# Two expert layers that open with six experts in a row, and an overflow table made beside the barrier

## The chip, the cores and the metric

The kernel runs on 8 cores of one Trainium2 chip. Each core computes 2,048 positions of one of two sequences and exchanges nothing with the others while it runs. The metric is the device time of the slowest core in microseconds (us); lower is better.

## What is computed

Each core computes its part of a two-layer decoder trunk with a width of 1024:

```python
h = h + short_conv_mixer(rms_norm(h), w_in, conv_w, w_out)      # layer 0
h = h + hierarchical_moe(rms_norm(h))                           # 32 experts, top 2
k, v = shared_kv(h)
h = h + sliding_window_attention(rms_norm(h), ..., k, v)        # layer 1
h = h + hierarchical_moe(rms_norm(h))
out = rms_norm(h)[:, N_META:]

# hierarchical_moe: top-1 of 4 groups, then top-2 of the 8 experts in it
for e in range(N_EXPERTS):                                      # D_EXPERT = 256
    hdn = silu(t @ w_gate[e]) * (t @ w_up[e])
    out = out + (hdn * combine[:, e:e + 1]) @ w_down[e]
```

The weights of one expert are 768 x 1024 numbers, 1.5 MB in bf16 and 3 MB in the f32 of the input.

## The kernel before

There are five phases with a barrier between them: `phase_conv`, `phase_moe(0)`, `phase_stream` (attention), `phase_moe(1)`, `phase_final`. Every engine has its own program, and semaphores with names (`S("down")`) order them. `S(x)` waits count upward; a DMA adds 16 when it has landed.

**Dispatch.** In `phase_conv` and `phase_stream` each finished tile of 256 positions (two blocks of 128 rows) is routed. `dispatch_dve` finds the two experts of each position and their slots, and `rows_pe` turns a block into rows, `rows_act` copies it into a row buffer `xr`, and `dispatch_pool` scatters that buffer twice (once for each chosen expert) into the table `xs` in HBM. There are two row buffers, so `rows_act` waits for the scatter of the block two before. PE's matmuls for the places (L333, L336) wait for `rows_act`.

**Slots.** Expert e has 160 rows of its own. Rows beyond that go to an overflow area, which is read in blocks of 128 rows. How many blocks there are is not known when the program is built, so it holds the most that there can be: 33 in layer 0 and 31 in layer 1. `overflow_dve` builds a table that gives each overflow block j its rows (`o_rx`) and its expert's weight rows (`o_rw`). Blocks that no expert needs get indices out of bounds; their gathers move next to nothing, but PE computes them all the same.

**Expert layers.** `SEQS[l]` is the order of units: "m" e is expert e, "o" j is overflow block j. Before, they alternate from the start: m0 m1 o0 o1 m2 o2 m3 o3 ... in layer 0 and m0 m1 o0 m2 o1 ... in layer 1. PE handles unit k with `GU_pe(k + 1)` (gate and up, L902), `XT_pe(k + 2)` (turning the rows, L865) and `DN_pe(k)` (down, L925), in that order. Whether L902 reads `sb_xT` or `sb_xU` tells an expert from an overflow block.

Weights stand in four places. `arena[0..2]` belongs to the experts, turn by turn: when expert i is done (`down`), the weights of i + 3 are fetched into its place. In layer 0 the even experts come directly from f32 by POOL's queue with a cast (`load_w`, L490), and the odd ones from 3 on come from a bf16 copy that POOL had made in the phase before, by SP's queue (`load_copied`, L496). In layer 1 all are copies. `arena[3]` and `wov` belong to the overflow blocks in turn: `load_wo(j + 2)` (L127, a gather on POOL's queue) is issued when block j is done. POOL's DMAs are taken from one queue in the order of their issue:

```python
if kind == "m":
    if i + 3 < NE and i + 3 not in COPIED[l]:
        pool.wait_ge(S("down"), G0 + k + 1)
        load_w(l, i + 3)
else:
    if i + 2 < J:
        load_wo(i + 2)
```

**Between the phases.** `overflow_dve` stands at the end of DVE's program of a dispatch phase, ahead of DVE's drain in the barrier. After the barrier POOL clears the five `xo` buffers, `arena[3]` and `wov`, then issues the first five row gathers and two weight gathers, and only then goes into its loop over the units.

## Time and profile before

| | us |
|---|---|
| median of 3 runs | 1986.07 (1983.62 to 1994.37) |
| the profiled execution | 1993.08 |
| its span on the slowest core, core 1 | 1991.6 |
| spans of the eight cores | 1940.1 to 1991.6 |
| PE, DVE, ACT, POOL busy on core 1 | 1311.3, 867.2, 751.0, 638.3 |

The profile is one execution, recorded on all cores; where nothing else is said, rows are those of core 1. Its phases there are: conv to 498 us, expert layer 0 to 909, attention to 1548, expert layer 1 to 1890, final norm to the end. No engine is busy all the time, so the sum of an engine's busy time bounds nothing: what a change is worth is read from the waits of the stage in which it lies. In rows of the timeline, the bracket at the end holds the idle time of the engine ahead of the row and what ended it.

### The profile page before, as it was taken

How to read it: one execution, taken by the hardware profiler on the slowest of the kernel's cores; microseconds unless marked ns; L12 is line 12 of the kernel's file. 1: busy time of each engine (PE TensorE's matmuls, PEld its weight loads, DVE VectorE, ACT ScalarE, POOL GpSimd, SP SyncE). 2: the span in 40 equal slices, each digit the busy share in tenths (PEclk: the TensorE clock that was granted, in tenths of full speed). 3: DMA queues.
4: the chain of work that ended last, by engine and by line, in shares of the span. 5: the costliest groups of instructions: out<-in, count | busy, mean ns of one | idle time of the engine just before them, and what ended most of it. 6: DMA issues, size and time to landing. Idle time of an engine off the chain costs nothing.

```text
span 1991.6 us, 34010 instructions; the slowest of 8 cores (1940.1 to 1991.6 us)
## 1 busy us (share of the span) xinstructions
PE 1311.3 (66%) x11490; PEld 995.2 (50%) x11490; DVE 867.2 (44%) x2149; ACT 751.0 (38%) x1197; POOL 638.3 (32%) x654
## 2 busy tenths in 40 slices
PE   3885888882377767771445676777742588888643
PEld 2774777762255545560222454555432465666432
DVE  1565565556122212221235477787635123222267
ACT  2443343331133323331335564666511133333343
POOL 3000111111432323212555545545101533332177
PEclk9888888885689989886677888888665799999855
DMA  9998555655478969866999999999993388887495
GB/s 165 274 197 112 89 91 91 96 95 118 114 200 217 236 174 235 215 182 140 161 136 139 139 136 145 138 131 126 127 154 122 127 260 265 258 259 260 131 311 196
DMA packets 97037, 336.56 MB, mean 169 GB/s; under 512 B 34960, under 2 KB 45584, under 8 KB 85780
## 3 DMA queue, kind: packets, MB, share of 16 engines
q0 software_dynamic: 54736, 188.52, 57.5%
q1 hardware_dynamic: 42132, 145.86, 22.3%
q8 instruction: 97, 1.59, 0.4%
q14 instruction: 72, 0.59, 0.1%
HBM read 539.40 MB, written 185.60 MB: 364 GB/s over the span
## 4 chain that ended last, share of the span: by engine, by line
PE 30%; DMA 29%; DVE 12%; issue 10%; POOL 7%; ACT 5%; another core or an unknown queue 4%; POOLq 1%; DVEq 1%; ACTq 0%
PE psb L902 11%; DMA xs<-sb_xr,sb_slot 9%; DMA sb_y<-ys,sb_slot 8%; PE psb L582 5%; DMA sb_arena<-wcat,sb_o_rw 4%; DMA sb_wov<-wcat,sb_o_rw 4%; PE psb L318 3%; PE psb L925 2%; DMA sb_arena<-w_in 2%; PE psb L594 2%; POOL sb_y L127 2%; PE psb L1240 2%; PE psb L865 1%; POOLq L237 1%
## 5 line engine op out<-in xcount | busy, mean ns | idle before, releaser
L1008 DVE TENSOR_TENSOR sb_hd<-psb,sb_sil 128x320 bf16<-128x320 f32 (+1 forms) x128 | 58.6, 458 | 509.9 <-PE psb L902 278.2
L582 PE MATMUL psb<-sb_xnA,sb_arena 128*128 128x256 bf16 (+1 forms) x1728 | 210.5, 288 | 23.0 <-DMA sb_arena<-w_in 19.7
L582 PEld LDWEIGHTS psb<-sb_xnA,sb_arena 128*128 128x128 bf16 x1728 | 176.5, 108 | 50.8 <-issue 25.3
L131 POOL DMA_INDIRECT xs<-sb_xr,sb_slot x66 | 75.2, 1140 | 392.3 <-DVE sb_slot L422 349.7
L902 PE MATMUL psb<-sb_xT,sb_arena 128*128 128x160 bf16 x2048 | 155.8, 235 | 63.3 <-ACT sb_xT L948 52.4
L902 PEld LDWEIGHTS psb<-sb_xT,sb_arena 128*128 128x128 bf16 x2048 | 144.3, 99 | 91.3 <-issue 91.3
L925 PE MATMUL psb<-sb_arena,sb_hd 128*128 128x512 bf16 (+1 forms) x640 | 167.1, 392 | 2.7 <-issue 1.4
L127 POOL DMA_INDIRECT sb_xo<-xs,sb_o_rx x64 | 65.9, 1030 | 302.9 <-PE psb L865 290.1
L948 ACT ACTIVATE sb_xT<-psb 128x1024 bf16<-128x1024 bf16 x64 | 65.5, 1024 | 196.7 <-PE psb L865 111.8
L957 ACT ACTIVATE sb_sil<-psb 128x320 f32<-128x320 f32 (+1 forms) x128 | 52.6, 411 | 170.4 <-PE psb L902 164.2
L971 ACT ACTIVATE sb_yo<-psb 128x1024 f32<-128x1024 f32 x64 | 65.5, 1024 | 123.5 <-PE psb L925 123.5
L902 PE MATMUL psb<-sb_xU,sb_arena 128*128 128x128 bf16 x1024 | 71.2, 234 | 52.0 <-DMA sb_arena<-wcat,sb_o_rw 43.9
L902 PE MATMUL psb<-sb_xU,sb_wov 128*128 128x128 bf16 x1024 | 71.7, 235 | 48.6 <-DMA sb_wov<-wcat,sb_o_rw 29.3
L1301 PE MATMUL psb<-sb_ident_sb,sb_y 128*128 128x128 f32 x136 | 27.8, 341 | 114.9 <-DVE sb_y L1490 113.0
L902 PEld LDWEIGHTS psb<-sb_xU,sb_arena 128*128 128x128 bf16 x1024 | 66.1, 106 | 67.0 <-issue 67.0
L902 PEld LDWEIGHTS psb<-sb_xU,sb_wov 128*128 128x128 bf16 x1024 | 66.7, 106 | 63.6 <-issue 63.6
L127 POOL DMA_INDIRECT sb_y<-ys,sb_slot x66 | 71.5, 1084 | 63.4 <-PE psb L1301 24.2
L925 PEld LDWEIGHTS psb<-sb_arena,sb_hd 128*128 128x128 bf16 (+1 forms) x640 | 54.9, 100 | 72.9 <-issue 37.5
L705 DVE TENSOR_TENSOR sb_u<-psb,sb_gcs 128x256 f32<-128x256 f32 (+1 forms) x72 | 29.4, 409 | 141.3 <-PE psb L582 110.6
L303 ACT ACTIVATE sb_xr<-psb 128x1024 bf16<-128x1024 bf16 x33 | 33.8, 1024 | 142.2 <-DMA xs<-sb_xr,sb_slot 95.2
L1017 DVE COPY sb_ym<-psb 128x1024 f32<-128x1024 f32 x64 | 77.8, 1216 | 17.3 <-PE psb L925 17.1
L967 ACT ACTIVATE sb_yh<-psb 32x1024 f32<-32x1024 f32 x64 | 64.2, 1003 | 46.6 <-PE psb L925 25.0
(212 smaller groups left out, 2923.6 us busy)
## 6 DMA issues: line engine op xcount, KB each, us to landing
wb<-wcat POOLq DMA_DIRECT2D x47, 1536.0 KB, 35.1
sb_arena<-wb SPq DMA_DIRECT2D x47, 1536.0 KB
ys<-sb_ym SPq DMA_DIRECT2D x64, 512.0 KB
sb_arena<-wcat POOLq DMA_DIRECT2D x17, 1536.0 KB
sb_xg<-xs SPq DMA_DIRECT2D x64, 256.0 KB
xs<-sb_zrow POOLq DMA_DIRECT2D x1, 10240.0 KB, 113.8
sb_h<-xT POOLq DMA_DIRECT2D x8, 1024.0 KB, 64.2
ys<-sb_yh SPq DMA_DIRECT2D x64, 128.0 KB
```

The lines of the kernel that those rows point to most:

```text
L127: return nc.gpsimd.indirect_dma_start(out=out, out_offset=None, in_=src, in_offset=bass.IndirectOffsetOnAxis(ap=idx, axis=0), bounds_check ...
L131: return nc.gpsimd.indirect_dma_start(out=dst, out_offset=bass.IndirectOffsetOnAxis(ap=idx, axis=0), in_=src, in_offset=None, bounds_check ...
L318: mm = nc.tensor.matmul(ps[:, 3584 + 64 * b:3584 + 64 * b + 36], lhsT=B["x32"][:, c, 128 * b:128 * b + 128], rhs=B["wr"][:, c, :], start=( ...
L582: mm = nc.tensor.matmul(ph(bank, half, n), lhsT=wcol(j, c, part), rhs=xn[ti % 2][:, c, :n], start=(c == 0), stop=(c == NCH - 1))
L902: mm = nc.tensor.matmul(ps[:, bank * 512 + f * n:bank * 512 + (f + 1) * n], lhsT=w_[:, col:col + 128], rhs=x_[:, c, 0:n], start=(c == 0), ...
L925: mm = nc.tensor.matmul(ps[0:b - a, (bank + half) * 512:(bank + half + 1) * 512], lhsT=hd[G % 2][:, f, a:b], rhs=w_[:, col:col + 512], sta ...
L948: nc.scalar.activation(out=xT[gm(l, i) % 5][:, :, 0:128], in_=ps[:, (n % 2) * 512:(n % 2) * 512 + 512].bitcast(BF16).rearrange("p (c x) -> ...
L957: nc.scalar.activation(out=sil[G % 2][:, :, 0:n], in_=ps[:, 1024:1024 + 2 * n].rearrange("p (f x) -> p f x", f=2), func=AF.Silu).then_inc( ...
L967: nc.scalar.activation(out=yh[g % 2][:], in_=ps[0:T2, 3072:4096], func=AF.Copy).then_inc(S("y67"), 1)
L971: nc.scalar.activation(out=yo[g % 2][:], in_=ps[:, 3072:4096], func=AF.Copy).then_inc(S("y67"), 1)
L1008: nc.vector.tensor_tensor(out=hd[G % 2][:, :, 0:n], in0=ps[:, 1536:1536 + 2 * n].rearrange("p (f x) -> p f x", f=2), in1=sil[G % 2][:, :, ...
L1017: nc.vector.tensor_copy(out=ym[g % 2][:], in_=ps[:, 2048:3072]).then_inc(S("ymc"), 1)
```

## The change

Five things are changed.

1. `SEQS` puts no overflow block among the experts until seven of them (m0 to m6) are in the sequence; the 33 and 31 blocks are spread over the remaining 25 experts. Since there are more blocks than experts left, some of them stand in pairs. In layer 0 the pairs are o0 o1 (behind m6), o4 o5, o9 o10, o14 o15, o18 o19, o23 o24 and o28 o29; before, there were o0 o1 and o16 o17. In layer 1 they are o0 o1, o6 o7, o12 o13, o18 o19 and o24 o25; before, there was none.
2. `overflow_dve` is issued behind DVE's drain, inside the barrier, so the barrier doesn't wait for the table.
3. `arena[3]` is cleared by DVE behind the table, no longer by POOL.
4. POOL issues the first gathers for the overflow blocks when its loop comes to k == 2.
5. Layer 0's dispatch has four row buffers instead of two, and the scatters are counted on four semaphores.

```diff
+ALONE = 6
+NXR = [4, 2]
...
         def sc_count(q, blocks):
-            return 32 * len([b for b in range(blocks) if b % 2 == q])
+            return 32 * len([b for b in range(blocks) if b % 4 == q])
...
                 seq.append(("m", e))
-                want = (e * NOV[l] + NE - 2) // (NE - 1) if e else 0
+                late = e - ALONE + 1
+                want = (late * NOV[l] + NE - ALONE - 1) // (NE - ALONE) if late > 0 else 0
...
             nc.vector.drain().then_inc(S("bar"), 1)
+            if table is not None:
+                overflow_dve(table)
             nc.gpsimd.drain().then_inc(S("bar"), 1)
...
-            q = bb % 2
+            old = bb - NXR[l]
             act.wait_ge(S("rowsT"), bb + 1)
-            act.wait_ge(S("sc%d" % q), sc_count(q, bb))
+            act.wait_ge(S("sc%d" % (old % 4)), sc_count(old % 4, old + 1))
...
-            V(nc.vector.tensor_copy(out=o_rw[l][:], in_=O["ri"]))
+            nc.vector.tensor_copy(out=o_rw[l][:], in_=O["ri"]).then_inc(S("table"), 1)
+            dve.wait_ge(S("table"), 2 * l + 1)
+            nc.vector.memset(arena[:, 3, :], 0.0).then_inc(S("table"), 1)
...
-                    nc.gpsimd.memset(arena[:, 3, :], 0.0)
                     nc.gpsimd.memset(wov[:], 0.0).then_inc(S("cleared"), 1)
-                    pool.wait_ge(S("cleared"), l + 1)
-                    for j in range(5):
-                        load_xo(j)
-                    for j in range(2):
-                        load_wo(j)
                     for k in range(K):
+                        if k == 2:
+                            pool.wait_ge(S("cleared"), l + 1)
+                            pool.wait_ge(S("table"), 2 * l + 2)
+                            for j in range(5):
+                                load_xo(j)
+                            for j in range(2):
+                                load_wo(j)
```

On PE, at the start of expert layer 0, this stands before (turning of rows L865, gate and up L902, down L925):

```order
L865 MATMUL psb<-sb_identb,sb_xg 128x128 x16
L902 MATMUL psb<-sb_xT,sb_arena 128x160 x64
L865 MATMUL psb<-sb_identb,sb_xo 128x128 x8
L925 MATMUL psb<-sb_arena,sb_hd 128x512 x4
L925 MATMUL psb<-sb_arena,sb_hd 32x512 x4
L902 MATMUL psb<-sb_xU,sb_arena 128x128 x32
```

and this now (the lines are 871, 908 and 931 there):

```order
L871 MATMUL psb<-sb_identb,sb_xg 128x128 x16
L908 MATMUL psb<-sb_xT,sb_arena 128x160 x64
L871 MATMUL psb<-sb_identb,sb_xg 128x128 x8
L931 MATMUL psb<-sb_arena,sb_hd 128x512 x4
L931 MATMUL psb<-sb_arena,sb_hd 32x512 x4
L908 MATMUL psb<-sb_xT,sb_arena 128x160 x32
```

The third unit was an overflow block (`sb_xo`, `sb_xU`) and is expert 2 now.

On POOL, at the same place, before:

```order
L830 MEMSET sb_xo 128x1024 x5
L831 MEMSET sb_arena 128x6144
L832 MEMSET sb_wov 128x6144
L127 DMA sb_xo<-xs,sb_o_rx 128x1024 x5
L127 DMA sb_arena<-wcat,sb_o_rw 128x6144
L127 DMA sb_wov<-wcat,sb_o_rw 128x6144
L127 DMA sb_xo<-xs,sb_o_rx 128x1024 x2
L490 DMA sb_arena<-wcat 128x6144
```

and now:

```order
L835 MEMSET sb_xo 128x1024 x5
L836 MEMSET sb_wov 128x6144
L499 DMA sb_arena<-wcat 128x6144
L129 DMA sb_xo<-xs,sb_o_rx 128x1024 x5
L129 DMA sb_arena<-wcat,sb_o_rw 128x6144
L129 DMA sb_wov<-wcat,sb_o_rw 128x6144
L499 DMA sb_arena<-wcat 128x6144
L129 DMA sb_xo<-xs,sb_o_rx 128x1024
L499 DMA sb_arena<-wcat 128x6144
```

A memset is gone, and the load of expert 4's weights (L499) stands ahead of the gathers for the blocks.

On POOL around a pair, before (m15, o15, m16, o16, o17, m17; L131 writes a block's result to `ys`):

```order
L490 DMA sb_arena<-wcat 128x6144
L127 DMA sb_xo<-xs,sb_o_rx 128x1024
L127 DMA sb_wov<-wcat,sb_o_rw 128x6144
L131 DMA ys<-sb_yo,sb_o_rx 37888x1024
L127 DMA sb_xo<-xs,sb_o_rx 128x1024
L127 DMA sb_arena<-wcat,sb_o_rw 128x6144
L131 DMA ys<-sb_yo,sb_o_rx 37888x1024
L127 DMA sb_xo<-xs,sb_o_rx 128x1024
L127 DMA sb_wov<-wcat,sb_o_rw 128x6144
L131 DMA ys<-sb_yo,sb_o_rx 37888x1024
L490 DMA sb_arena<-wcat 128x6144
```

Three blocks' gathers stand between two direct loads (L490), where elsewhere there are two. Now the same stands at m9, o4, o5, m10, o6, m11, and at each later pair:

```order
L499 DMA sb_arena<-wcat 128x6144
L129 DMA sb_arena<-wcat,sb_o_rw 128x6144
L133 DMA ys<-sb_yo,sb_o_rx 37888x1024
L129 DMA sb_xo<-xs,sb_o_rx 128x1024
L129 DMA sb_wov<-wcat,sb_o_rw 128x6144
L133 DMA ys<-sb_yo,sb_o_rx 37888x1024
L129 DMA sb_xo<-xs,sb_o_rx 128x1024
L129 DMA sb_arena<-wcat,sb_o_rw 128x6144
L133 DMA ys<-sb_yo,sb_o_rx 37888x1024
L499 DMA sb_arena<-wcat 128x6144
```

## Rows read from the trace of the kernel before

**Rows 1.** The page: the chain that ended last, by engine.
```profile
PE 30%; DMA 29%; DVE 12%; issue 10%; POOL 7%; ACT 5%; another core or an unknown queue 4%; POOLq 1%; DVEq 1%; ACTq 0%
```

**Rows 2.** Spans of two cores.
```profile
core 1: 1991.6 us, clock 0.813
...
core 4: 1969.5 us, clock 0.804
```

**Rows 3.** Timeline (start, duration, engine, line): row buffers in `phase_conv`, second and last tile.
```profile
179.53 1.02 ACT L303 ACTIVATE sb_xr<-psb 128x1024 bf16<-128x1024 bf16 x1 [19.31 <-DMA xs<-sb_xr,sb_slot]
...
180.81 0.18 PE L333 MATMUL psb<-sb_r_selb,sb_triu 128*128 128x32 bf16 x1 [14.77 <-ACT sb_xr L303]
...
473.19 1.02 ACT L303 ACTIVATE sb_xr<-psb 128x1024 bf16<-128x1024 bf16 x1 [4.69 <-DMA xs<-sb_xr,sb_slot]
...
476.88 0.18 PE L333 MATMUL psb<-sb_r_selb,sb_triu 128*128 128x32 bf16 x1 [1.51 <-ACT sb_xr L303]
```

**Rows 4.** Timeline: end of `phase_conv` and opening of expert layer 0.
```profile
482.52 0.17 DVE L422 CAST sb_slot<-sb_r_sf 128x4 int32<-128x4 f32 x1
...
497.48 0.18 DVE L479 CAST sb_o_rw<-sb_arena 128x33 int32<-128x33 f32 x1
...
497.90 4.51 POOL L830 MEMSET sb_xo<- 128x1024 bf16 x5 [8.46 <-DVEq L236]
...
504.07 2.67 PE L902 MATMUL psb<-sb_xT,sb_arena 128*128 128x160 bf16 x32
...
540.35 3.57 PE L902 MATMUL psb<-sb_xU,sb_arena 128*128 128x128 bf16 x32 [19.72 <-DMA sb_arena<-wcat,sb_o_rw]
```

**Rows 5.** Groups of DVE by line: busy us, mean ns.
```profile
L694 DVE MEMSET sb_zrow<- 128x1024 bf16 x1 | 0.9, 912 | 3.7 <-DMA sb_cw<-cw 3.7
```

**Rows 6.** Timeline of core 4: gate and up of o0 and o1, layer 0.
```profile
533.31 3.57 PE L902 MATMUL psb<-sb_xU,sb_arena 128*128 128x128 bf16 x32 [12.67 <-DMA sb_arena<-wcat,sb_o_rw]
...
546.05 3.57 PE L902 MATMUL psb<-sb_xU,sb_wov 128*128 128x128 bf16 x32 [6.81 <-DMA sb_wov<-wcat,sb_o_rw]
```

**Rows 7.** Timeline: expert 7's gate and up, layer 0.
```profile
610.96 2.37 PE L902 MATMUL psb<-sb_xT,sb_arena 128*128 128x160 bf16 x32 [1.38 <-ACT sb_xT L948]
```

**Rows 8.** Timeline: four of POOL's direct loads, and the pair o16 o17, layer 0.
```profile
577.18 0.57 POOL L490 DMA_DIRECT2D sb_arena<-wcat  x1 [2.51 <-PE psb L925]
...
688.94 0.57 POOL L490 DMA_DIRECT2D sb_arena<-wcat  x1 [5.07 <-PE psb L925]
...
715.20 0.57 POOL L490 DMA_DIRECT2D sb_arena<-wcat  x1 [10.15 <-PE psb L925]
...
719.49 1.00 POOL L127 DMA_INDIRECT sb_wov<-wcat,sb_o_rw  x1 [0.27 <-issue]
...
733.67 3.43 PE L902 MATMUL psb<-sb_xU,sb_wov 128*128 128x128 bf16 x32 [10.89 <-DMA sb_wov<-wcat,sb_o_rw]
...
748.50 0.57 POOL L490 DMA_DIRECT2D sb_arena<-wcat  x1 [1.93 <-PE psb L925]
```

**Rows 9.** DMA issues of core 6, three stretches: KB each, median us to landing.
```profile
sb_arena<-wcat POOLq DMA_DIRECT2D x12, 1536.0 KB, 15.0
...
sb_arena<-wb SPq DMA_DIRECT2D x1, 1536.0 KB, 7.5
...
sb_arena<-wb,sb_o_rw POOLq DMA_INDIRECT x11, 6.2
```

**Rows 10.** Stretches: busy us of PE, PEld, DVE, ACT, POOL; clock; DMA share; GB/s.
```profile
606.00:706.00 100.00, 74.46 (x836) 55.86 (x833) 25.65 (x44) 34.51 (x46) 31.73 (x34) 0.97 0.93 235
...
1600.00:1700.00 100.00, 82.49 (x958) 61.86 (x956) 28.80 (x52) 38.03 (x51) 30.85 (x31) 0.98 0.86 261
```

**Rows 11.** Timeline: expert layer 1, opening, o5's gather and gate, expert 7.
```profile
1553.77 3.43 PE L902 MATMUL psb<-sb_xT,sb_arena 128*128 128x160 bf16 x32
...
1579.32 3.57 PE L902 MATMUL psb<-sb_xU,sb_wov 128*128 128x128 bf16 x32 [9.30 <-DMA sb_wov<-wb,sb_o_rw]
...
1619.80 0.99 POOL L127 DMA_INDIRECT sb_arena<-wb,sb_o_rw  x1 [0.27 <-issue]
...
1628.40 1.95 PE L902 MATMUL psb<-sb_xU,sb_arena 128*128 128x128 bf16 x32 [0.28 <-DVE sb_xU L991]
...
1633.99 2.37 PE L902 MATMUL psb<-sb_xT,sb_arena 128*128 128x160 bf16 x32 [1.37 <-ACT sb_xT L948]
```

More of the change, by code:

```diff
@@ L227, in build_program, with barrier @@
         nbar = [0]
-        def barrier(waits):
+        def barrier(waits, table=None):
             nbar[0] += 1
@@ L263, in dispatch_buffers @@
             B["xnb"] = sb(stack, "xnb", [128, NCH, TW], BF16)
-            B["xr"] = [sb(stack, "xr%d" % i, [128, D], BF16) for i in range(2)]
+            B["xr"] = [sb(stack, "xr%d" % i, [128, D], BF16) for i in range(NXR[l])]
             for k, w in (("lg", 36), ("gmax", 1), ("gm", 4), ("gsh", 4), ("gsum", 1), ("em", 32), ("sel1", 32),
@@ L299, in rows_act @@
             bb = blk_id(l, d) + b
-            q = bb % 2
+            old = bb - NXR[l]
             act.wait_ge(S("rowsT"), bb + 1)
-            act.wait_ge(S("sc%d" % q), sc_count(q, bb))
-            nc.scalar.activation(out=B["xr"][q][:], in_=ps[:, 3584:4096].bitcast(BF16), func=AF.Copy).then_inc(S("xr"), 1)
+            act.wait_ge(S("sc%d" % (old % 4)), sc_count(old % 4, old + 1))
+            nc.scalar.activation(out=B["xr"][bb % NXR[l]][:], in_=ps[:, 3584:4096].bitcast(BF16), func=AF.Copy).then_inc(S("xr"), 1)
         def dispatch_pe(l, d, i, B):
@@ L428, in dispatch_pool @@
                 bb = blk_id(l, d) + b
-                q = bb % 2
                 pool.wait_ge(S("slot"), tile_id(l, d) + 1)
@@ L434, in dispatch_pool, with overflow_dve @@
                 for k in range(2):
-                    scatter(xs[:], slot[l][:, blk_of(l, d) + b, k:k + 1], B["xr"][q][:].bitcast(U16), NSLOT - 1).then_inc(S("sc%d" % q), 16)
-        def overflow_dve(l, le, lc):
+                    scatter(xs[:], slot[l][:, blk_of(l, d) + b, k:k + 1], B["xr"][bb % NXR[l]][:].bitcast(U16), NSLOT - 1).then_inc(S("sc%d" % (bb % 4)), 16)
+        def overflow_dve(l):
             J = NOV[l]
-            room = flat[:, 18432:20480].bitcast(F32)
+            room = arena[:, 3, :].bitcast(F32)
+            le, lc = room[:, 800:800 + 32 * J], room[:, 800 + 32 * J:800 + 64 * J]
             O, at = {}, 512
@@ L736, in conv_dve @@
                     dve.wait_ge(S("uhalo"), NS)
-                    J = NOV[0]
-                    overflow_dve(0, B["x32"].rearrange("p c x -> p (c x)")[:, 0:32 * J], u[:].rearrange("p c x -> p (c x)")[:, 0:32 * J])
                 conv_sp()
@@ L744, in phase_conv @@
                 conv_dve()
-                barrier([("sc%d" % q, sc_count(q, NKB)) for q in range(2)])
+                barrier([("sc%d" % q, sc_count(q, NKB)) for q in range(4)], 0)
                 retire(("jgate", "jval", "gcs", "gbs", "u", "uhalo", "tap0", "tap1", "tap2", "ymul", "wo", "hadd", "xnA"), NS)
+                retire(("ssA", "lnA", "rsA"), NT0)
         def phase_moe(l):
@@ L789, in moe_sp @@
                 def moe_sp():
-                    for q in range(2):
+                    for q in range(4):
                         sp.wait_ge(S("sc%d" % q), sc_count(q, NKB + 16 * l))
@@ L794, in moe_sp @@
                     for k in range(K):
-                        if k + 2 < K and seq[k + 2][0] == "m" and seq[k + 2][1] + 3 < NE:
-                            load_x(seq[k + 2][1] + 3)
-                        elif k == 0:
-                            for kk in (0, 1):
-                                if seq[kk][0] == "m":
-                                    load_x(seq[kk][1] + 3)
+                        for kk in (0, 1, 2) if k == 0 else (k + 2,):
+                            if kk < K and seq[kk][0] == "m" and seq[kk][1] + 3 < NE:
+                                load_x(seq[kk][1] + 3)
                         kind, i = seq[k]
@@ L826, in moe_pool @@
                 def moe_pool():
-                    for q in range(2):
+                    for q in range(4):
                         pool.wait_ge(S("sc%d" % q), sc_count(q, NKB + 16 * l))
@@ L1506, in phase_stream @@
                 stream_dve()
-                barrier([("sc%d" % q, sc_count(q, NKB + 16)) for q in range(2)])
+                barrier([("sc%d" % q, sc_count(q, NKB + 16)) for q in range(4)], 1)
         def phase_final():
```

2 lines of the change are left out of this document (removed).

## The prediction

> **What bounds the kernel now.** I read the chain that ended last, then the waits of the four places that the change touches, then the traffic there. The chain gives PE 30% and DMA 29% of the span [rows 1]: no engine is the bound, a stage is as long as its waits. So I price each edit in its own stage on core 1, the slowest of the eight [rows 2], and look at core 4 for a core that differs. The profiled execution took 1993.08 us for a span of 1991.6. The median of the runs is 1986.07, 7.0 less, so I make the sum on the span and take the same difference from 1986.
>
> **Row buffers.** In the second tile ACT waits 19.3 us for the scatter of the block two before, and PE stands 14.8 of them ahead of L333 [rows 3]. With four buffers the block needs the scatter of the block four before; in this tile there is none. What was hidden behind ACT is small (DVE's selection and PE's other matmuls of that step go on), so I take PE's 14.8. The last tile has the same wait, 4.7 us on ACT, of which PE shows 1.5 directly [rows 3]; the selection of DVE it must also wait for allows about 3. Sum: **-18** (bounds -15 and -20). The stages behind it move as a whole, and the weight copies are paced by PE, not by this wait.
>
> **Table and clearing beside the barrier.** The last slots are cast at 482.7 and the table ends at 497.7, 15.0 later; POOL is let go at 497.9, by DVE's drain, and expert 0's gate starts at 504.1, 21.4 after the slots [rows 4]. Now the barrier waits for the scatters alone, which end some microseconds earlier. But DVE itself still has the table ahead of it and then the memset of 6144 bf16 columns. The trace has no such memset on DVE; the nearest row is 912 ns for 1024 columns [rows 5], so 6144 take 5.2 to 5.5 us. DVE is free 15.0 + 0.1 + 5.3 = 20.4 after the slots, then copies the first turned rows (0.9) and PE turns expert 1's rows (1.0): gate at 22.4. The barrier's gain is eaten by DVE: **+1** (bounds -4, if the memset is nearly free, and +10, below). In layer 1 the first gate starts at 1553.8 [rows 11] and waits for the scatters, not for the table, so nothing there: 0.
>
> By the Trainium skill (VectorE: DVE Perf Modes, "Zero memsets can be issued as uint32 (trn2)") a zero memset takes a cycle per element of 4 bytes if it is issued so; half the row's time, 2.7 us, would make this term -1.6 instead of +1. The row was a zero memset of bf16 itself, and I go by it.
>
> **The opening of layer 0.** Before, expert 7's gate starts at 611.0, 106.9 after expert 0's [rows 4, 7]; PE stood 19.7 of it for the weights of o0 [rows 4]. On core 1 that gather is a real one; on core 4 both first blocks are real, waits of 12.7 and 6.8, the starts 12.7 apart, 3.6 of that PE's own: some 9 us of queue for a real gather [rows 6]. Now: a unit takes 5.0 (eleven from o0 to m7 of layer 1, 1579.3 to 1634.0 [rows 11]). Experts 0 to 2 have their weights already; the first place comes free at about 9.5. From there it is DMA that paces. A direct and a copied load with all traffic of two experts go through a cycle of 22.4 us (five between the loads at 577.2 and 688.9 [rows 8]) at a DMA share of 0.93 [rows 10]: 20.8 of DMA. Up to expert 6 it needs two such, and on this core the real gather: 9.5 + 1 + 41.6 + 9 = 61. Then the units m6, o0, o1, whose weights have landed, at about 4 each: expert 7 at 73. That has seven experts and two blocks behind it, before it was seven experts and seven blocks: **-34** for what stands ahead of expert 7, and five blocks more remain behind it. (Bounds: 60 if the latencies of a quiet queue hold, 7.5 for a copied load [rows 9]; 82 if all nine units run like the alternating ones.)
>
> **The pairs of layer 0.** Behind expert 7 there was one pair and now there are six. A pair leaves the second block's gather one unit less to land in, and it queues behind a direct load that takes 15.0 us to land [rows 9]. The trace shows the price once: at o16 o17 the gather is issued at 719.5, four us after a direct load, PE waits 10.9 for it, and the cycle from 715.2 to 748.5 takes 33.3 instead of 22.4: +11 [rows 8]. What comes after the pair is not visibly shorter. Three of the new pairs stand behind an even expert, as this one, and three behind an odd one; there the wait moves to the block behind the pair, by my count of places in the queue a little less, 8 to 9. Five more at 9: **+45** (bounds 20, if a pair costs only the 4 us of its block on PE, and 55).
>
> **The opening of layer 1.** Expert 7 is at 80.2 [rows 11]. Now: 9.5 + 1 + 7.5 for expert 3's weights on a quiet queue [rows 9], then three experts at DMA's pace. Two units of 5.0 at a share of 0.86 [rows 10] are 8.5 of DMA: 18 + 26 + 12 for the three units = 56. **-25** (bounds -30 and -18).
>
> **The pairs of layer 1.** There are four behind expert 7, and before there was none. A normal block has 8.6 us from the issue of its gather (1619.8) to its gate (1628.4) [rows 11], and the gather lands in 6.2 [rows 9]: no wait. In a pair it has one unit less, about 4: a wait of 2 to 3, and 1 to 2 more at the block behind. With the block's own 4 us that is 8. After a pair the traffic is behind by less, and the waits of 1.4 for turned rows [rows 11] may shrink: 7. **+28** (bounds 16 and 36).
>
> **Sum.** -18 + 1 - 34 + 45 - 25 + 28 = -3. The span of core 1 comes to 1989, the median to **1983**. The two openings win 59, and the pairs, which are the same blocks at a worse place, take 73 back; what stays is the conv stage. Core 4 has two real gathers, its opening wins 9 less: 1969.5 - 18 + 21 + 3 = 1976 on this sum, so core 1 stays the slowest, though not by much.
>
> **Rivals.**
> - *The pairs are cheap* (chance 0.20). A pair costs only its 4 us on PE: 20 + 16 in place of 73, a sum of -40, 1946; half of it gives 1965. For it: the traffic per expert is the same as before, and with more blocks per expert DMA has more air. Against it: rows 8 show the wait with DMA far from full behind it; it is latency in a queue.
> - *The pairs cost more than that, and it gets slower* (0.20). Everything but the pairs sums to -76. From 76 on the pairs decide: at 13 in layer 0 and 9 in layer 1 they cost 101, and the time is 1986 + 25 = 2011; at 12 and 8 it is 2002. The place is L902's wait for `sb_o_rw` gathers behind every direct load. For it: the pair of rows 8 cost 11 in a stretch where no opening had drawn the loads together. Against it: it would have to be more than the one case shown.
> - *The buffers only move the wait* (0.07). The scatters' landing at 179.5 could also hold what follows on POOL's queue. Then conv wins 0 to 3: 1998.
> - *The table is held by POOL's memsets* (0.05). Two tiny casts at the end of the table would stand behind memsets of 0.9 and 5.2 us that now run beside it. Price up to 10, in layer 0 alone: 1992. The Trainium skill (SBUF — State Buffer, "Who interferes with whom") says that a copy or cast of DVE in a 2-port mode and a GpSimd instruction block each other for the whole instruction. No row before has the two side by side.
> - *The sum as it stands* (0.48): 1983, with a range of its own of 1970 to 1997.
>
> **How the numbers follow.** 0.5%, 10 us, is about what a measurement of this kernel can tell from no change. Below 1976: the cheap pairs and a quarter of the likeliest, 0.32. Above 1996: the dear pairs, most of the buffers' rival and a little of the likeliest, 0.26. Between: 0.42. The range of 1950 to 2004 leaves out half of the cheap pairs' stretch and the dear ones' upper half.
>
> **What would show it.** Row buffers: no ACT wait for `xs` scatters in the second tile. Table: DVE's memset of about 5 us, and expert 0's gate 22 us after the last slots. Openings: expert 7's gate 73 and 56 us after expert 0's. Pairs: direct loads 31 to 33 us apart around each pair in layer 0, 22 to 23 elsewhere; in layer 1, waits of L902 for gathers at each pair and nowhere else. I am wrong if the cycle around a pair isn't longer by more than 5, if an opening takes as long as before, or if another core with real blocks becomes slowest.

## The result and the profile after

The changed kernel takes 2026.18 us (median of ten runs) where the kernel before takes 1992.54 beside it (ten runs). The ratio, which leaves out executions in the chip's slower state, is **1.016 [1.012, 1.020]**: it is slower, by less than 2%. Run once more, on another chip, it had 1.013 [1.010, 1.017]. I had forecast 1983, with 2004 as the upper end. The profiled execution took 2016.33 us.

The spans of the cores (first row core 0, now the slowest; answers to [rows 2]):

```profile
core 0: 2013.9 us, clock 0.809
core 1: 1997.4 us, clock 0.820
...
core 4: 1996.4 us, clock 0.802
core 5: 1973.6 us, clock 0.808
```

The chain that ended last, by engine ([rows 1]), has more PE and hardly less DMA:

```profile
PE 35%; DMA 27%; DVE 14%; issue 10%; ACT 5%; POOL 4%; another core or an unknown queue 3%; POOLq 1%; DVEq 1%; ACTq 0%; SPq 0%
```

**Conv and the start of layer 0**, timeline of core 1 (start, duration, engine, line). The first row is the second tile's row buffer, the rest is the end of the phase:

```profile
164.22 1.02 ACT L310 ACTIVATE sb_xr<-psb 128x1024 bf16<-128x1024 bf16 x1 [3.30 <-PE psb L350]
...
464.92 0.17 DVE L429 CAST sb_slot<-sb_r_sf 128x4 int32<-128x4 f32 x1
...
477.64 0.88 DVE L478 TENSOR_SCALAR sb_arena<-sb_arena 128x33 f32<-128x33 f32 x1
478.63 0.20 DVE L479 SCALAR_TENSOR_TENSOR sb_arena<-sb_arena 128x33 f32<-128x33 f32 x1
...
480.49 0.82 DVE L485 TENSOR_SCALAR sb_arena<-sb_arena,sb_cst_sb 128x33 f32<-128x33 f32 x1
481.41 0.82 DVE L486 CAST sb_o_rw<-sb_arena 128x33 int32<-128x33 f32 x1
483.65 5.18 DVE L488 MEMSET sb_arena<- 128x6144 bf16 x1 [1.42 <-issue]
...
477.54 4.66 POOL L835 MEMSET sb_xo<- 128x1024 bf16 x5 [6.93 <-POOLq L244]
482.14 5.25 POOL L836 MEMSET sb_wov<- 128x6144 bf16 x1
...
490.51 4.74 PE L908 MATMUL psb<-sb_xT,sb_arena 128*128 128x160 bf16 x34
```

ACT's wait of 19.31 for a scatter [rows 3] is gone, the last slots are there at 465.1 instead of 482.7. The memset on DVE takes 5.18. Expert 0's gate starts 25.4 after the slots, not 22.4: the table ends 17.1 after them instead of 15.0, and DVE stands 1.42 ahead of the memset, where I had 0.1.

**The opening of layer 0** on core 1 (gate and up, L908, of experts 3, 4, 5, of o0, and of expert 7; [rows 4, 7]). Then the stretch of 60 us from expert 0's gate, of both kernels in turn (busy us of PE, PEld, DVE, ACT, POOL; clock; DMA share; GB/s):

```profile
512.57 3.98 PE L908 MATMUL psb<-sb_xT,sb_arena 128*128 128x160 bf16 x32 [8.21 <-DMA sb_arena<-wb]
522.38 4.02 PE L908 MATMUL psb<-sb_xT,sb_arena 128*128 128x160 bf16 x32 [3.12 <-DMA sb_arena<-wcat]
549.86 4.10 PE L908 MATMUL psb<-sb_xT,sb_arena 128*128 128x160 bf16 x32 [21.18 <-DMA sb_arena<-wb]
...
560.77 1.96 PE L908 MATMUL psb<-sb_xU,sb_arena 128*128 128x128 bf16 x32
...
569.70 2.37 PE L908 MATMUL psb<-sb_xT,sb_arena 128*128 128x160 bf16 x32 [0.25 <-ACT sb_xT L954]
```

```profile
490.51:550.51 60.00, 27.50 (x240) 21.97 (x239) 8.14 (x13) 12.64 (x15) 8.20 (x9) 0.73 0.85 194
```

```profile
504.00:564.00 60.00, 26.48 (x250) 20.15 (x248) 6.75 (x10) 9.76 (x13) 23.43 (x17) 0.70 0.51 119
```

PE works 27 of the 60 us as before. The wait for o0's weights has become three waits for expert weights, 21.18 for expert 5's alone, under a DMA share of 0.85 where it was 0.51: expert 7 starts 79.2 after expert 0, not 73. The gather for o0, issued at 512.2, is no longer waited for: PE comes to o0 at 560.77 without a wait. (On core 4 it lands at 536.4, twenty ahead of expert 5's gate.)

**Behind expert 7.** First the pair o9 o10 of core 1 in layer 0: a direct load, the gathers of o9 (648.81) and of o10 (658.35), and the gates of both. Then o5, m11, the pair o6 o7, m12 and o8 in layer 1 of core 1. Then stretches of core 1 that answer to [rows 10]:

```profile
643.23 0.57 POOL L499 DMA_DIRECT2D sb_arena<-wcat  x1 [2.03 <-PE psb L931]
...
648.81 1.00 POOL L129 DMA_INDIRECT sb_wov<-wcat,sb_o_rw  x1 [0.27 <-ACT sb_yo L977]
...
658.35 0.99 POOL L129 DMA_INDIRECT sb_arena<-wcat,sb_o_rw  x1 [0.27 <-issue]
...
658.39 1.95 PE L908 MATMUL psb<-sb_xU,sb_wov 128*128 128x128 bf16 x32 [1.24 <-DMA sb_wov<-wcat,sb_o_rw]
666.55 3.36 PE L908 MATMUL psb<-sb_xU,sb_arena 128*128 128x128 bf16 x32 [3.93 <-DMA sb_arena<-wcat,sb_o_rw]
```

```profile
1644.17 1.95 PE L908 MATMUL psb<-sb_xU,sb_arena 128*128 128x128 bf16 x32 [0.28 <-DVE sb_xU L997]
1649.78 2.37 PE L908 MATMUL psb<-sb_xT,sb_arena 128*128 128x160 bf16 x32 [1.39 <-ACT sb_xT L954]
1653.73 1.95 PE L908 MATMUL psb<-sb_xU,sb_wov 128*128 128x128 bf16 x32 [0.28 <-DVE sb_xU L997]
1662.26 3.10 PE L908 MATMUL psb<-sb_xU,sb_arena 128*128 128x128 bf16 x32 [4.30 <-DMA sb_arena<-wb,sb_o_rw]
1668.15 2.37 PE L908 MATMUL psb<-sb_xT,sb_arena 128*128 128x160 bf16 x32 [0.56 <-ACT sb_xT L954]
1673.38 1.95 PE L908 MATMUL psb<-sb_xU,sb_wov 128*128 128x128 bf16 x32 [1.55 <-DMA sb_wov<-wb,sb_o_rw]
```

```profile
606.00:706.00 100.00, 76.17 (x823) 58.42 (x824) 24.06 (x42) 32.10 (x43) 29.92 (x32) 0.90 0.75 190
1600.00:1700.00 100.00, 76.53 (x878) 58.52 (x876) 24.84 (x44) 35.41 (x47) 29.26 (x29) 0.95 0.74 230
```

The DMA share fell from 0.93 to 0.75 and from 0.86 to 0.74 (over the whole stretch from expert 7's gate on, from 0.82 to 0.75 and from 0.80 to 0.70): behind the opening DMA is less full than before, and PE still waits, at each pair or at the block behind it. It is not bytes that are short but lead.

One block behind a pair stands in neither of my terms: o2, behind o0 and o1, which is computed after expert 7. Its row on core 1 in layer 1, and the row of the block behind expert 7 (o6) in the kernel before:

```profile
1614.63 3.57 PE L908 MATMUL psb<-sb_xU,sb_wov 128*128 128x128 bf16 x32 [7.32 <-DMA sb_wov<-wb,sb_o_rw]
```

```profile
1637.95 1.95 PE L902 MATMUL psb<-sb_xU,sb_wov 128*128 128x128 bf16 x32 [0.28 <-DVE sb_xU L991]
```

From expert 7's gate to expert 8's it takes 16.9 now and took 9.2 (means over the cores); in layer 0, 20.5 and 15.4.

**Stage by stage.** The table holds means over the eight cores of one profiled execution each, by the starts of PE's gates: "gate" from the last slots to expert 0's gate, "open" from there to expert 7's, "rest" from there to the last unit's.

| kernel | slots at | gate | open 0 | rest 0 | open 1 | rest 1 |
|---|---|---|---|---|---|---|
| before | 479 | 21.3 | 98 | 297 | 77 | 221 |
| changed | 463 | 25.3 | 77 | 336 | 63 | 258 |
| difference | -16 | +4 | -21 | +39 | -14 | +37 |
| my sum (core 1) | -18 | +1 | -34 | +45 | -25 | +28 |

The differences and +1 for attention come to +30, the growth of the mean span (1963.6 to 1993.7).

The rests split into work and waiting. Five more blocks in layer 0 and four in layer 1 are 20 and 16 us of PE at 4 each. The time that PE waits for gathers (`sb_o_rw`) from expert 7 on was 64 and 5 us (layer 0, layer 1; means over the cores) and is 82 and 26: 18 and 21 more.

### The profile page after: what moved, and what is told of

The parts are those of the page before. It is cut to its first block, busy times and chain, and to the rows that moved or that the text cites. A ratio compares the mean times of both kernels' runs of the same rounds, so it can differ in the third digit from the quotient of the medians.

```text
span 2013.9 us, 33906 instructions; the slowest of 8 cores (1973.6 to 2013.9 us)
## 1 busy us (share of the span) xinstructions
PE 1311.2 (65%) x11378; PEld 1012.3 (50%) x11490; DVE 877.3 (44%) x2151; ACT 751.3 (37%) x1197; POOL 629.1 (31%) x652
## 3 DMA queue, kind: packets, MB, share of 16 engines
q1 hardware_dynamic: 42132, 145.86, 21.7%
## 4 chain that ended last, share of the span: by engine, by line
PE 35%; DMA 27%; DVE 14%; issue 10%; ACT 5%; POOL 4%; another core or an unknown queue 3%; POOLq 1%; DVEq 1%; ACTq 0%; SPq 0%
PE psb L908 11%; DMA sb_y<-ys,sb_slot 7%; PE psb L591 5%; DMA xs<-sb_xr,sb_slot 5%; DMA sb_arena<-wcat,sb_o_rw 4%; PE psb L325 4%; PE psb L931 3%; PE psb L603 3%; DMA sb_wov<-wcat,sb_o_rw 3%; DMA sb_arena<-wcat 2%; PE psb L871 2%; DMA sb_arena<-w_in 2%; PE psb L1246 2%; POOL sb_y L129 1%
## 5 line engine op out<-in xcount | busy, mean ns | idle before, releaser
L1014 DVE TENSOR_TENSOR sb_hd<-psb,sb_sil 128x256 bf16<-128x256 f32 (+1 forms) x128 | 58.6, 458 | 553.3 <-PE psb L908 436.6
L908 PE MATMUL psb<-sb_xT,sb_arena 128*128 128x160 bf16 x2048 | 167.0, 245 | 90.4 <-DMA sb_arena<-wb 40.8
L908 PEld LDWEIGHTS psb<-sb_xT,sb_arena 128*128 128x128 bf16 x2048 | 155.7, 103 | 118.2 <-issue 118.1
L931 PE MATMUL psb<-sb_arena,sb_hd 128*128 128x512 bf16 (+1 forms) x584 | 153.4, 385 | 4.8 <-ACT sb_yh L973 1.3
L963 ACT ACTIVATE sb_sil<-psb 128x256 f32<-128x256 f32 (+1 forms) x128 | 52.5, 410 | 226.4 <-PE psb L908 222.2
L908 PE MATMUL psb<-sb_xU,sb_arena 128*128 128x128 bf16 x1024 | 77.9, 246 | 67.5 <-DMA sb_arena<-wcat,sb_o_rw 48.6
L908 PEld LDWEIGHTS psb<-sb_xU,sb_arena 128*128 128x128 bf16 x1024 | 72.4, 112 | 82.3 <-issue 82.3
L908 PE MATMUL psb<-sb_xU,sb_wov 128*128 128x128 bf16 x1024 | 70.5, 233 | 44.4 <-DMA sb_wov<-wcat,sb_o_rw 26.6
L908 PEld LDWEIGHTS psb<-sb_xU,sb_wov 128*128 128x128 bf16 x1024 | 65.3, 105 | 59.1 <-issue 59.1
L1246 PE MATMUL psb<-sb_xq,sb_arena 128*128 128x256 bf16 x512 | 72.4, 303 | 18.2 <-DVE sb_rp L1431 10.6
```

Source lines behind the costliest of these rows:

```text
L908: mm = nc.tensor.matmul(ps[:, bank * 512 + f * n:bank * 512 + (f + 1) * n], lhsT=w_[:, col:col + 128], rhs=x_[:, c, 0:n], start=(c == 0), ...
L931: mm = nc.tensor.matmul(ps[0:b - a, (bank + half) * 512:(bank + half + 1) * 512], lhsT=hd[G % 2][:, f, a:b], rhs=w_[:, col:col + 512], sta ...
L1246: mm = nc.tensor.matmul(ph(4, half, n), lhsT=w3[:, c, col + half * 128:col + half * 128 + 128], rhs=x_[:, c, :n], start=(c == 0), stop=(c ...
```

## The experiments

Ratios are to the kernel before on the same chip, with 95% intervals, five rounds each. "Changed" beside them is 1.013, from the repeat.

**1. Row buffers alone.** The kernel before with

```diff
+NXR = [4, 2]
-            return 32 * len([b for b in range(blocks) if b % 2 == q])
+            return 32 * len([b for b in range(blocks) if b % 4 == q])
```

and the lines that belong to it.

> The kernel before with nothing but the four row buffers of layer 0 and the four scatter semaphores. My theory (each part acts in its own stage, and the stages behind it move as a whole): the conv stage is 16 us shorter on every core, as it was in the changed kernel, and nothing else moves; 16 us less than before, ratio 0.992. Rival (the buffers only move the wait, and what the trace of the changed kernel shows as a gain comes back later): ratio 0.999 to 1.001.

Measured **0.992 [0.990, 0.994]**, 16 us; slots at 463, all other stages within 6 of before. The wait does not come back.

**2. The old order in the changed kernel** (both edits below), and **3. the new order in the kernel before** (`want` alone, the other way round; it issues its gathers ahead of the loop):

```diff
-                late = e - ALONE + 1
-                want = (late * NOV[l] + NE - ALONE - 1) // (NE - ALONE) if late > 0 else 0
+                want = (e * NOV[l] + NE - 2) // (NE - 1) if e else 0
...
-                        if k == 2:
+                        if k == 0:
```

> The changed kernel with the order of units of before (m0 m1 o0 o1 m2 ...); table and clearing beside the barrier and the four buffers stay, and POOL issues the first gathers when its loop comes to k == 0. My theory (the order of the units is what made it slower, the rest is a gain of 12: 16 from the buffers less 4 for the first gate that comes later): 12 us less than before, ratio 0.994, and expert 0's gate 25 us after the last slots. Rival A (the order is worth nothing by itself, the loss comes from the table and the clearing on DVE and what they delay): slower than before by 10 or more. Rival B (with blocks early, the first gathers now come later than in the kernel before and PE stands for them): some 8 us of the gain lost, ratio 0.998.

> The kernel before with the new order of the units alone (six experts alone at the start, then the pairs), its gathers issued ahead of the loop, table and buffers as before. My theory (the parts add): the changed kernel is 1.6 per cent slower, 32 us, with 12 us of gain from the other parts in it, so the order alone costs 44 us, ratio 1.022. Rival (the order and the later gathers hurt each other, and the order alone is nearly neutral, as I predicted from the sum of openings and pairs): ratio 1.000 to 1.007.

Measured **0.987 [0.981, 0.993]** and **1.020 [1.013, 1.026]**. The order alone makes it slower; buffers and table together win 26 us, not the 12 that I had expected. **4. The changed kernel again:**

> The changed kernel itself, once more, so that it stands beside the experiments on their own chip. The order alone gave 1.0195 and the other two parts together 0.9869; if the parts add, the whole is 1.006, where the first measurement had 1.0158 [1.0121, 1.0195]. Theory one (the parts don't add: the first gathers, issued when POOL comes to k == 2, or the clearing on DVE cost more in the new order): 1.013 to 1.018 again. Rival (the first measurement's chip was another one, and the parts add): 1.006.

Measured **1.013 [1.010, 1.017]**. If the parts added it would be 1.006; the gap of 0.007 is no wider than the intervals of the two parts together, so the ratios alone don't settle it, and the stages do. In the old order the table beside the barrier costs 3.6 at the gate and takes 12 from open 0 (98 to 86.6) and 8 from open 1 (78 to 70), because the first block is due third there and its gather leaves sooner: on core 5 o0's weight gather is issued 16.0 us behind expert 0's gate with the buffers alone, and 5.5 behind it here. The new order, with its first block due eighth, has less use for that: 81 to 77 and 59 to 62. I had set down the whole gain of both openings to the order; it gives 17 or 18 a layer, as the order alone shows (98 to 81, 77 to 59).

**5. No gather for a pair's second block**, **6. none for the block behind the pair either.** In this data none of these blocks holds a row; they multiply with the weights that stand in their place.

```diff
+                    if (l, j) in SECOND:
+                        return
                     pool.wait_ge(S("down"), unit_o[(l, j - 2)] + 1 if j >= 2 else 0)
```

> The changed kernel in which the second block of each pair behind the first one (o5, o10, o15, o19, o24, o29 in layer 0; o7, o13, o19, o25 in layer 1) issues no weight gather and waits for none: it multiplies with the weights that stand in its place. In this data none of these blocks holds a row. All of PE's work stays. My theory (a pair costs 8 to 9 us, of which 4 are the block's own time on PE and the rest the wait for a gather that has one unit less to land in, behind a load): ten pairs win 4 to 5 each, 40 us less than the changed kernel, ratio against the kernel before 0.996. Rival A (the price is PE's own time and the traffic's pace, the gather's wait is only where it shows): at most 10 us less, ratio 1.011 or more. Rival B (the wait moves to the block behind the pair, whose own gather is issued no earlier): half, 20 us less, ratio 1.006.

> As the kernel without the second block's gather, and the block behind each pair issues and waits for no weight gather either. It multiplies with what stands in its place; none of these blocks holds a row in this data. My theory (both blocks have one unit less between the freeing of their buffer and their gate, so with one gather gone the wait went to the other: in layer 1 the block behind the pair waited 3.3 instead of 1.5): now no wait is left, in layer 1 a pair and the expert behind it take 12.1 + 8.3 = 20.4 us instead of 25.6 and the stretch from expert 7 to the end is 20 shorter than in the changed kernel; in layer 0 it is 30 to 40 shorter; ratio 0.985 to 0.992. Rival (DMA's pace in layer 0 holds all that the gathers give back): layer 1's 20 alone, beside what was already won, ratio 0.999 or more.

Measured **1.006 [1.003, 1.009]**, which is rival B's number, and **0.979 [0.975, 0.983]**, more than I had expected. PE's work is the same in the changed kernel and both of these. The first one's rows of the same place as above (o6, o7, m12, o8 of layer 1, core 1), then the second's:

```profile
1639.83 1.95 PE L919 MATMUL psb<-sb_xU,sb_wov 128*128 128x128 bf16 x32 [0.28 <-DVE sb_xU L1008]
1643.99 1.96 PE L919 MATMUL psb<-sb_xU,sb_arena 128*128 128x128 bf16 x32
1648.27 2.37 PE L919 MATMUL psb<-sb_xT,sb_arena 128*128 128x160 bf16 x32 [0.56 <-ACT sb_xT L965]
1655.35 1.95 PE L919 MATMUL psb<-sb_xU,sb_wov 128*128 128x128 bf16 x32 [3.39 <-DMA sb_wov<-wb,sb_o_rw]
```

```profile
1596.45 1.95 PE L919 MATMUL psb<-sb_xU,sb_wov 128*128 128x128 bf16 x32 [0.28 <-DVE sb_xU L1008]
1600.61 1.96 PE L919 MATMUL psb<-sb_xU,sb_arena 128*128 128x128 bf16 x32
1604.89 2.37 PE L919 MATMUL psb<-sb_xT,sb_arena 128*128 128x160 bf16 x32 [0.56 <-ACT sb_xT L965]
1608.85 1.95 PE L919 MATMUL psb<-sb_xU,sb_wov 128*128 128x128 bf16 x32 [0.28 <-DVE sb_xU L1008]
```

Without the second block's gather the wait stands at the block behind the pair, 3.39. Without both it is gone, and layer 1's rest falls from 261 to 239, layer 0's from 334 to 283. Both buffers have one unit less between `down` and the next gate where a pair stands; 68 us (1.013 to 0.979) go with these gathers. Not all of that is a price of the new order: PE's waits for gathers from expert 7 on fall from 76 and 26 in the repeat to 32 and 8, and in layer 0 the kernel before had 64 of them already. o2's wait stays, since its gather stays (16.4 from expert 7 to expert 8 in layer 1).

**7. The gather ahead of the direct load.**

```diff
-                                load_w(l, i + 3)
+                                held.append(i + 3)
...
                                 load_wo(i + 2)
+                        if held and (kind == "o" or seq[k + 1][0] == "m"):
+                            load_w(l, held.pop())
```

> The changed kernel in which POOL issues the direct load of layer 0 behind the next block's gather instead of ahead of it (the load is some 4 us later, the gather the same). Layer 1 has no direct loads and stays. My theory (in layer 0 the gathers wait in the queue behind the direct load's bytes): the waits for gathers, 2.3 to 10.4 us in the cycles of the changed kernel, fall to 0 to 3; bounded by DMA's pace the stretch behind expert 7 becomes 20 to 40 us shorter, ratio 0.995 to 1.005. Rival A (the waits are the gather's own time from issue to landing, whatever stands ahead): within 5 us of the changed kernel. Rival B (DMA's pace: the waits go from the gathers to the experts' weights): within 5 us, with waits ahead of L908 on sb_xT.

Measured **1.014 [1.010, 1.019]**: nothing, as both rivals had it. Core 1, the pair o9 o10 of layer 0 (o9, o10):

```profile
659.74 1.95 PE L912 MATMUL psb<-sb_xU,sb_wov 128*128 128x128 bf16 x32 [0.28 <-DVE sb_xU L1001]
674.54 3.57 PE L912 MATMUL psb<-sb_xU,sb_arena 128*128 128x128 bf16 x32 [10.57 <-DMA sb_arena<-wcat,sb_o_rw]
```

A direct load takes some 12 to 17 us to land, and within that time some gather is always issued behind it; the swap changes which one. In means over cores 0 to 3 the pair behind an odd expert takes 23.7 here and 19.7 in the repeat of the changed kernel, the one behind an even expert 14.3 and 24.9. The waits for gathers don't fall in sum (84 in layer 0, 76 in the repeat), but they move with the loads. That speaks for my theory as to what a gather waits for (rival A, a gather's own time whatever stands ahead, would leave them in place; rival B would put them at the experts), and against it in that the order of issue could mend it.

**8. The first weight gathers two units later** (`k == 4`).

> The changed kernel with the two first weight gathers (o0, o1) issued when POOL's loop comes to k == 4 instead of k == 2; the row gathers stay. My theory (in the opening of layer 0 the real gathers share DMA with the weights of experts 4 and 5, for which PE waits 6 and 21.7 us on core 0): on the cores with two real blocks (0 and 4) the wait at expert 5 falls by about 8 and a smaller one, 0 to 4, appears at o0; expert 7's gate comes 5 us earlier there, nothing changes on the cores without real blocks; the whole 3 to 5 us less than the changed kernel, ratio lower by 0.002. Rival (the opening is paced by the bytes, whatever their order): the same time, the wait only goes from expert 5 to o0.

Measured **1.015 [1.011, 1.020]**, open 0 at 78 as in the changed kernel, as the rival had it. On core 0 the wait at expert 5 falls from 28.8 in the repeat to 3.4, and 7.0 at expert 6, 4.5 at o0 and 5.7 at o1 stand in its place. The waits move and the opening is no shorter (92 on core 0, 89 in the repeat). This fits the rival's reason, one stock of bytes whatever the order, and doesn't prove it. Cores without a real overflow block (3, 5, 6) need 70 for the opening in the changed kernel's own trace, with one (1, 2, 7) 76 to 82, with two (0, 4) 84 and 88: 7 to 9 for each real gather.

**9. Three experts alone** (`ALONE = 3`), and **10. the old order with layer 0's one pair taken to the opening**:

```diff
+                want = e if l or e == 0 else 2 if e == 1 else e + 2
```

> The changed kernel with the number of experts at the start cut from 6 to 3: five blocks ahead of expert 7 instead of two in each layer, three pairs behind expert 7 in layer 0 and one in layer 1 (changed kernel six and four, before one and none). My theory (each block that leaves the opening wins 1.5 to 2 there and costs 8 to 9 behind): between the old order's 0.987 and the changed kernel's 1.013, at two extra pairs of nine in layer 0 and one of layer 1: 0.987 + 0.010 = 0.997. Rival (the loss comes from the start of the layer being without blocks, and is there as soon as the blocks wait for some experts): 1.008 or more.

> The kernel with the old order, four row buffers and the table beside the barrier, in which layer 0's one pair in mid-layer (o16 o17) is taken to the opening: m0 m1 o0 o1 m2 o2 o3 m3 o4 and so on, eight blocks ahead of expert 7 instead of seven. Layer 1 stays. My theory (blocks in the opening are computed while PE would wait for expert weights anyway, a pair in mid-layer costs 11 against two normal cycles): the opening grows by 1 to 5, behind it 11 to 13 go, 6 to 12 less than with the old order, ratio 0.981 to 0.984. Rival (a pair costs the same wherever it stands): 0.987, as with the old order.

Measured **0.998 [0.994, 1.001]** and **0.982 [0.976, 0.988]**. The loss grows with the number of blocks that leave the opening: 0.987, 0.998 and 1.013 with seven, five and two blocks ahead of expert 7 in layer 0 (each ratio from another chip). In the tenth, with eight, the opening of layer 0 grew by 6 and the rest fell by 11; the 5 that are left are inside the interval of the 0.987 that it is compared with.

**11. A third weight buffer for overflow blocks**, in the changed kernel, and **12. in the old order**:

```diff
+                wov2 = sb(st, "wov2", [128, 6144], BF16)
-                    pool.wait_ge(S("down"), unit_o[(l, j - 2)] + 1 if j >= 2 else 0)
+                    pool.wait_ge(S("down"), unit_o[(l, j - 3)] + 1 if j >= 3 else 0)
```

> The changed kernel with a third weight buffer for overflow blocks (the gather of block j is issued when block j - 3 is done, one block earlier), for which two of the five row buffers xo are given up; POOL clears 3.4 us longer at each layer's start. Every block gathers its weights. My theory (the price of a pair is the missing unit of lead; with both gathers at the pair left out the ratio was 0.979): layer 1's pairs cost their 4 us alone, 20 less behind expert 7; layer 0 30 to 50 less; ratio 0.980 to 0.990. Rival A (the gathers stand in a queue whose length follows from the traffic, and more lead only means a longer queue): within 0.005 of the changed kernel's 1.013. Rival B (three row buffers in place of five make the turned rows late): waits of L871 on sb_xo, ratio over 1.0.

> The same third weight buffer in the kernel with the old order, four row buffers and the table beside the barrier. My theory: the waits of the normal cycles of layer 0 (5.6 or 3.9 us in every second one, 13 in the pair) go, down to DMA's pace of 20.8 to 21.5 us for two experts where they take 23.0 to 23.7 now: 25 to 40 less in layer 0, nothing in layer 1, ratio 0.967 to 0.975, the fastest of all so far. Rival (DMA's pace already holds the old order): 0.985 or more.

Measured **0.977 [0.972, 0.983]** and **0.967 [0.962, 0.972]**. With one unit more of lead and every gather in place, the waits for gathers from expert 7 on fall to 24 and 0 in the eleventh, o2's among them (9.4 from expert 7 to expert 8 in layer 1). Layer 1 shows the pairs and o2 alone, as the old order has neither there and gains nothing: its rest falls from 261 (the repeat) to 233 in the new order and goes from 220 to 219 in the old, and the 14 between them are about the four blocks' own time. In layer 0 the old order gains too, so the 3.6% of the new one are not the price of the pairs alone. The same pair o9 o10 of layer 0, core 1, in the first of the two, and its stretch:

```profile
641.09 1.95 PE L910 MATMUL psb<-sb_xU,sb_arena 128*128 128x128 bf16 x32 [0.28 <-DVE sb_xU L999]
646.60 1.95 PE L910 MATMUL psb<-sb_xU,sb_wov 128*128 128x128 bf16 x32 [1.29 <-DVE sb_xU L999]
```

```profile
606.00:706.00 100.00, 81.72 (x974) 61.46 (x974) 27.57 (x49) 38.87 (x52) 37.91 (x39) 1.00 0.96 238
```

The DMA share is 0.96 again where it was 0.75. But expert 0's gate came 34.0 after the slots, on seven cores in the eleventh and on all in the twelfth. DVE and POOL of core 5 in the twelfth:

```profile
477.89 5.09 DVE L484 TENSOR_SCALAR sb_arena<-sb_arena,sb_cst_sb 128x33 f32<-128x33 f32 x1
483.09 5.09 DVE L485 CAST sb_o_rw<-sb_arena 128x33 int32<-128x33 f32 x1
...
477.70 5.25 POOL L836 MEMSET sb_wov<- 128x6144 bf16 x1
482.89 5.25 POOL L837 MEMSET sb_wov<- 128x6144 bf16 x1
```

Two instructions on 33 columns last as long as the memset of POOL beside each.

**13. POOL's memsets wait for the table**, in the changed kernel (with its five `xo`), and **14. in the twelfth**:

```diff
+                    pool.wait_ge(S("table"), 2 * l + 1)
                     for i in range(3):
                         nc.gpsimd.memset(xo[i][:], 0.0)
```

> The changed kernel in which POOL waits for the end of the table before its memsets. My theory (the tensor_scalar and cast instructions of DVE are held by a memset of POOL beside them): L478, L485 and L486 of DVE take 0.18 to 0.24 again instead of 0.82 to 0.97, expert 0's gate stands 22 to 23 us after the last slots in layer 0 instead of 25.4; POOL's memsets end at about 25 after the slots, ahead of the first gathers. 3 us less, ratio 1.010 beside the changed kernel's 1.013 (below what this measurement can tell; the trace decides). Rival (DVE's short instructions are slow for another reason, as the drain or the barrier's waits): the same durations and 25.4.

> The kernel with the old order, three weight buffers for overflow blocks, four row buffers and the table beside the barrier, in which POOL's memsets wait for the end of the table. My theory: the two instructions of 5.09 us on DVE take 0.2 again and expert 0's gate stands 22 to 23 us after the last slots instead of 34.0; POOL's memsets (13 us) end at about 28, so the first gathers land for o0 some 5 us late; 6 to 11 us less, ratio 0.961 to 0.964. Rival (the first gathers, which must wait for the memsets, then set the pace of the opening): 0.967 as before, the gain of the gate given back ahead of o0.

Measured **1.009 [1.005, 1.013]** and **0.956 [0.951, 0.961]**, the fastest of all, 4.4% below the kernel before. The same place, core 5 of the fourteenth:

```profile
478.62 0.24 DVE L484 TENSOR_SCALAR sb_arena<-sb_arena,sb_cst_sb 128x33 f32<-128x33 f32 x1
478.97 0.18 DVE L485 CAST sb_o_rw<-sb_arena 128x33 int32<-128x33 f32 x1
480.57 5.18 DVE L487 MEMSET sb_arena<- 128x6144 bf16 x1 [1.42 <-PE psb L873]
...
479.27 2.73 POOL L836 MEMSET sb_xo<- 128x1024 bf16 x3 [9.74 <-DVE sb_o_rw L485]
```

0.24 and 0.18 instead of 5.09 twice; the gate is at 23.4 or 23.5 on every core, in both kernels. In the thirteenth that is 2 us, too few for the ratio to show. In the fourteenth it is 10.6, of which the first gathers, now held by the memsets until 493.2, take 5 back ahead of o0 and o1 (open 0 is 78.0, and 72.9 in the twelfth). The ratio moved by 1.1%, 22 us, more than these 5.6 and more than I had expected; the two kernels ran on two chips, and the traces don't tell the rest.

## Why the prediction was wrong, by its steps

**The step that failed: the size of the two openings, and a wait at their end that I left out.** I took -34 and -25 (my own 80.2 and 56 give 24); the means over the cores are -21 and -14, 24 of the 33 us by which the sum is off. The block behind the opening's own pair, o2, adds 5 and 8 more: I counted the pairs behind expert 7 and left out that o0 o1, ahead of it, shorten the lead of o2 behind it. The openings' size failed in three ways. I took core 1, whose opening before was the longest of all (107 against 92 to 104), and let its gain stand for the chip; on core 1 itself they were -28 and -18. I had the experts from 3 on come at the even pace of [rows 8, 10], 64 us for a core without real gathers; those cores took 70. And in the opening before, blocks were computed while PE would have waited for experts anyway. On core 5 the changed kernel takes 69.5 us to expert 7 with two blocks ahead of it, 25 of them waits for four experts' weights; the fourteenth takes 66.6 with seven blocks and waits 5 for two gathers. Taking five blocks out of layer 0's opening bought 17 us in the kernel before (98 to 81), 9 with the table beside the barrier (86.6 to 77) and nothing with three buffers (72.9 in the twelfth, 75.6 in the eleventh). The experiments bear this out: one, three and six alone lose more and more.

**The pairs of layer 0** were +45 (nine each). The rest is +39 in the mean (34 on core 1), of which o2 is 5, so five pairs cost 34, some 7 each. The mechanism is the one of [rows 8]: a gather with one unit less, near a direct load. PE waits 7 to 12 at the second block behind an even expert and 3 to 8 at the block behind the pair behind an odd one, as I had it. The size was too high, since the normal cycles of odd experts, which I had as not visibly shorter, fell from 15.9 to 11.3 us (cores 4 to 7): two experts between pairs take 17 to 19, not the 22 to 23 of my list of signs.

**The pairs of layer 1** were +28 at 7 each. The rest is +37, of which o2 is 8, so four pairs cost 30, 7.5 each. I had a wait of 2 to 3 in the pair and 1 to 2 at the block behind it; by the means of four cores each the traces show 2.6 to 3.4 and 1.2 to 2.6. The normal cycles are 0.1 to 0.3 shorter, less than the 1 a pair that I took off. My sign "at each pair and nowhere else" failed at o2.

**Row buffers**: -18, measured -16, as shown by their own run. **Start of layer 0**: +1, measured +4. DVE's memset was as long as I had it, 5.18 for 5.2 to 5.5. Of the 3 us that were missing, 2 are what POOL's memsets do to three of its other instructions, and 1.3 is the stand ahead of the memset. The first was a rival with a chance of 0.05 and a price up to 10; the thirteenth and fourteenth show it as the cause, at 2 us in this kernel and 10.6 with a longer clearing. That is the rule of the Trainium skill (SBUF — State Buffer, "Who interferes with whom"), which says that a DVE copy or cast in a 2-port mode and a GpSimd instruction block each other for a whole instruction: the trace agrees, a cast of 33 columns took 5.09 us beside a memset of 5.25, while scalar_tensor_tensor (L479, 0.20) ran beside POOL unharmed. The clearing as uint32 that the Trainium skill describes (VectorE: DVE Perf Modes, "Zero memsets can be issued as uint32 (trn2)") wasn't run, so no run here shows its price.

**Core 1 stays the slowest**: wrong. Core 0 grew by 49. It has two real blocks, its opening of layer 0 won only 14 (84, with 21.7 us of wait at expert 5), its rests grew by 49 and 33. Core 1 grew by 6 between the two profiled executions, near my -3, but not by my terms: its stages are -18, +4, -28, +34, -18 and +38, and -7 for what I had taken as unmoved. The metric is a maximum over cores, and I had reckoned only core 1 and core 4, from one execution. Which core is the slowest changes: in the seventeen executions of the kernel before that stand beside the thirteenth it is core 0 in eight and core 1 in six. In the repeat all cores grew, by 24 to 47 (medians), core 0 most, while cores 4 and 7 were the slowest of the kernel before and, but for one execution, of the changed one.

Of the rivals, the dear pairs named the right side and not the right place: the rests grew by 76 together, o2's 13 with them, less than the 101 I gave them, and the openings won 35, not 59. The rival that the pairs are cheap had the blocks' own 36 us right; the other 39 are waits.

Open: the changed kernel had 1.016 and 1.013 on two chips; how much of that is the chip can't be told. What spreads the traffic of the openings over 70 us on a core without a real block, where my sum had 64, was not taken apart, nor was why o2 waits 5 to 8 us in layer 1 where later blocks behind a pair wait 1 to 3.

## What to carry to other kernels

Work that fills a stretch in which an engine waits for something else costs little there, or nothing; before it is moved, ask what it will stand beside instead, and count how many units of lead each transfer behind it keeps, over the borders of your stages too. With two buffers taken in turn, two users side by side shorten the lead of the second and of the one behind; here another buffer mended that, and another order of issue did not. A sum made on the slowest core alone misses the core that becomes the slowest: reckon it for one core of each kind.
